# Issuing the mixing stages' small work one piece at a time between dense products

## The diff under test

Three new queues (`taps_`, `blocks`, `y_halves`) and a fourth for the outputs of the differential attention (`outs`) are served once per step. The convolution's two taps, its gate and its rounding into halves go into `taps_` as four entries, three ticks apart; the eight block sums of each compression go into `blocks` as four entries of two; the roundings of a branch's input go into `y_halves`. The rotary turn waits 5 ticks instead of 3, the gate turn 10 instead of 6, the compression's second product waits 6 ticks behind its activation, and the differential attention's outputs have seven places instead of four. Modulation rows are taken up at every third step instead of at each one. The three operations for lambda move up ahead of the keys.

```diff
+        small, turns, light, lows, taps_, outs = [], [], [], [], [], []
+        y_halves, blocks = [], []
...
         def step():
             tick[0] += 1
             run_later(turns, 1)
             run_later(lows, 1)
+            run_later(taps_, 1)
+            run_later(blocks, 1)
+            run_later(outs, 1)
+            run_later(y_halves, 1)
             run_later(small, 4)
-            run_later(light, 1)
+            if tick[0] % 3 == 0:
+                run_later(light, 1)
...
-                later(turns, 3, turn)
+                later(turns, 5, turn)
...
             def kp_add(w_, src, came):
                 b = GR.next()
-                u = add("block_pos", b=b.ap, kp=KP[w_], src=src, pos=..., came=came, free=b.free)
-                b.free = [DVE(u)]
-                kp_t[w_] = DVE(u)
+                turned = PE(add("block_turn", b=b.ap, src=src, came=came, free=b.free))
+                b.free = None
+
+                def block(j0, odd):
+                    u = add("block_pos", ..., came=[came, turned], j0=j0, odd=odd)
+                    if odd:
+                        kp_t[w_][j0] = DVE(u)
+                        if j0:
+                            b.free = [DVE(u)]
+                for n in range(4):
+                    later(blocks, 2 + 1 * n, lambda n=n: block(n // 2, n % 2))
...
                     def one_(j=j, jj=jj):
+                        while kp_t[w_][half] is None:
+                            run_later(blocks, 1, True)
...
-                    later(small, 2 if half == 0 else 0, one_)
+                    later(small, 7 if half == 0 else 0, one_)
...
+                def finish():
+                    u = add("phi2", parts=parts, came=a)
+                    cc_t[0] = evac(dst, src, [PE(u)])
+                    b.free = [cc_t[0]]
+                later(turns, 6, finish)
...
+            heads_out = [OB[:, k, :] for k in range(4)] + [MG[:, 6, k * P:k * P + P] for k in (1, 2, 3)]
+            of = [[] for _ in heads_out]
...
                 def s3():
-                    if i == 0:
-                        run_later(turns, force=True)
...
-                    later(turns, 3, scale)
+                    later(outs, 4, scale)
...
-                        later(turns, 5, turn)
+                        later(outs, 12, turn)
...
-                later(turns, 6, turn)
+                later(turns, 10, turn)
...
-            rope(r[0], KC, "kc", lambda d: kp_add(0, KC, d))
+            rope(r[0], KC, "kc", lambda d: later(turns, 4, lambda: kp_add(0, KC, d)))
...
-            kp_add(1, VC, vc_t)
+            later(turns, 4, lambda: kp_add(1, VC, vc_t))
...
+                    run_later(taps_, force=True)
                     u = add("conv", ...)
-                    u2 = add("conv_taps", ...)
                     b.free = gs_free[0] = [DVE(u)]
-                    ab_free[c % 2] = [DVE(u2)]
-                    y_ks.append(split(GG, YH[:, c, :], YL[:, c, :], [DVE(u2)], [stored[0], *diff_end]))
+                    def tap(by, back, ...):
+                        add("conv_tap", cv=GS[1], acc=GG, tap=taps[:, by:by + 1], back=back, came=came)
+                    def gated(c=c, ab_t=ab_t):
+                        u2 = add("conv_gate", acc=GG, ab=MG[:, c % 2, :], ab_t=ab_t)
+                        ab_free[c % 2] = [DVE(u2)]
+                        conv_t[0] = DVE(u2)
+                    def halves(c=c):
+                        y_ks.append(split(GG, YH[:, c, :], YL[:, c, :], [conv_t[0]], [stored[0], *diff_end]))
+                    for n, fn in enumerate((lambda tap=tap: tap(1, 1), lambda tap=tap: tap(0, 2), gated, halves)):
+                        later(taps_, 1 + 3 * n, fn)
...
-                y_ks = [split(Y[:, c, :], YH[:, c, :], YL[:, c, :], [y_t[key]], [yt]) for c in range(4)]
+                y_ks = []
+                for c in range(4):
+                    later(y_halves, 1 + 3 * c, lambda c=c, ...: y_ks.append(
+                        split(Y[:, c, :], YH[:, c, :], YL[:, c, :], [came], [free])))
```

More of the change, by code:

```diff
@@ L426, in build @@
         tab, prm = (s_ct, 16), (s_pt, 16)
-        small, turns, light, lows = [], [], [], []
+        small, turns, light, lows, taps_, outs = [], [], [], [], [], []
+        y_halves, blocks = [], []
         tick = [0]
@@ L451, in finish_bg @@
                 tick[0] += 1
-                for queue in (turns, small, light):
+                for queue in (turns, outs, small, light):
                     run_later(queue, 1)
-            run_later(turns, force=True)
+            for queue in (turns, outs):
+                run_later(queue, force=True)
         def step():
@@ L741, in mix @@
             rope_chunks("dq", DQ)
+            u = add("lam_dots", lb=LB, sc=OB[:, 0, :], lam=LAM, came=(s_lam, 16))
+            a = evac(LAM[:, 2:4], LAM[:, 0:2], [DVE(u)], ACT.Exp)
+            lam_t = DVE(add("lam_end", lam=LAM, came=a, init=LAM_INIT[l]))
             rope_chunks("dk", DK)
@@ L749, in mix @@
                 p.done(t)
-            u = add("lam_dots", lb=LB, sc=OB[:, 0, :], lam=LAM, came=(s_lam, 16))
-            a = evac(LAM[:, 2:4], LAM[:, 0:2], [DVE(u)], ACT.Exp)
-            lam_t = DVE(add("lam_end", lam=LAM, came=a, init=LAM_INIT[l]))
             KP = [MG[:, 2 + 2 * i:4 + 2 * i, :].rearrange("p a n -> p (a n)")[:, 0:992].rearrange("p (j g n) -> p j g n", j=16, g=2)
@@ L760, in mix @@
             cc_t = [None]
-            kp_t = [None, None]
+            kp_t = [[None, None], [None, None]]
             def kp_add(w_, src, came):
                 b = GR.next()
-                u = add("block_pos", b=b.ap, kp=KP[w_], src=src, pos=Q(("pos", l))[:, w_ * 16:w_ * 16 + 16], came=came, free=b.free)
-                b.free = [DVE(u)]
-                kp_t[w_] = DVE(u)
+                turned = PE(add("block_turn", b=b.ap, src=src, came=came, free=b.free))
+                b.free = None
+                def block(j0, odd):
+                    u = add("block_pos", b=b.ap, kp=KP[w_], src=src, pos=Q(("pos", l))[:, w_ * 16:w_ * 16 + 16], came=[came, turned], j0=j0, odd=odd)
+                    if odd:
[4 more added lines that the diff above has]
+                    later(blocks, 2 + 1 * n, lambda n=n: block(n // 2, n % 2))
             def phi_panel(w_, half):
@@ L775, in one_ @@
                     def one_(j=j, jj=jj):
+                        while kp_t[w_][half] is None:
+                            run_later(blocks, 1, True)
                         u = add("phi", out=b.ap[:, 0:2 * NCMP], w=p.v[:, j, :], x=KP[w_][:, jj, :, :].rearrange("p g n -> p (g n)"),
-                                first=jj == 0, last=jj == 15, weights=p.w, kp=kp_t[w_], free=b.free if jj == 0 else [], end=j == 7)
+                                first=jj == 0, last=jj == 15, weights=p.w, kp=kp_t[w_][half], free=b.free if jj == 0 else [], end=j == 7)
                         if j == 7:
@@ L787, in second_layer @@
                 if w_ == 0:
-                    u = add("phi2", parts=[(b.ap[g * 64:g * 64 + 64, 0:NCMP], Q(("w2k", l)), h_[g]) for g in range(2)], came=a)
-                    cc_t[0] = evac(KCP[:, 0:NCMP], b.ap[:, 0:NCMP], [PE(u)])
-                else:
-                    u = add("phi2", parts=[(b.ap[0:NCMP, 64 * g:64 * g + 64], h_[g], Q(("w2v", l))) for g in range(2)], came=a)
-                    cc_t[0] = evac(VCP[0:NCMP, :], b.ap[0:NCMP, 0:P], [PE(u)])
-                b.free = [cc_t[0]]
+                    parts, dst, src = [(b.ap[g * 64:g * 64 + 64, 0:NCMP], Q(("w2k", l)), h_[g]) for g in range(2)], KCP[:, 0:NCMP], b.ap[:, 0:NCMP]
+                else:
+                    parts, dst, src = [(b.ap[0:NCMP, 64 * g:64 * g + 64], h_[g], Q(("w2v", l))) for g in range(2)], VCP[0:NCMP, :], b.ap[0:NCMP, 0:P]
+                def finish():
[3 more added lines that the diff above has]
+                later(turns, 6, finish)
             y_t = {}
@@ L799, in mix @@
             SA[0].free = SA[0].free + SA[1].free
-            ptf, of = [[], []], [[]]
+            ptf = [[], []]
+            heads_out = [OB[:, k, :] for k in range(4)] + [MG[:, 6, k * P:k * P + P] for k in (1, 2, 3)]
+            of = [[] for _ in heads_out]
             turn_no, strip, held = [0], [0, PB, PBY[0], PBY[1]], []
@@ L850, in diff_item @@
                 z = {}
+                mine = [(4 * h + k) % 7 for k in range(4)]
+                o = heads_out[mine[i]]
                 def s1():
@@ L867, in s3 @@
                     u = add("diff_out", b=b.ap[:, 0:P], p=PTB[j], v=DV[:, :, h * P:h * P + P], n=i + 1, came=z["t"], v_t=dv_t,
-                            free=b.free, o=OB[:, i, :], o_free=of[0], ss=stat(), rr=stat(), rs=rs)
+                            free=b.free, o=o, o_free=of[mine[i]], ss=stat(), rr=stat(), rs=rs)
                     ptf[j] = [PE(u)]
@@ L872, in scale @@
                     def scale():
-                        z["o"] = DVE(add("diff_scale", o=OB[:, i, :], rs=rs, by=1.0 - LAM_INIT[l], came=[POOL(u), ACT_(u)]))
-                    later(turns, 3, scale)
```

(46 more changed lines are left out.)

## What the kernel has to compute

```python
def token_mixing(x, ...):
    z = x @ w_in
    a_b, a_c, a_v, d_q, d_k, d_v, n_q, n_kv, n_g, m_g = split(z)
    y_a = a_b * causal_dwconv(a_c * a_v, conv_a_w)          # three taps, 512 channels
    dq, dk = partial_rope(d_q), partial_rope(d_k)
    y_b = diff_attention(dq, dk, d_v, lam, ...)             # 4 heads, two softmaxes each
    kc_c = gelu((blocks(kc) + pos) @ phi_w1[0]) @ phi_w2[0] # 31 blocks of 32 tokens
    vc_c = gelu((blocks(vc) + pos) @ phi_w1[1]) @ phi_w2[1]
    y_c = g0 * attn(nq, kc_c, vc_c) + g1 * attn(nq, ks, vs) + g2 * attn(nq, kw, vw)
    merged = sum(sigmoid(m_g[i]) * (y_i @ w_branch[i]) for i, y_i in enumerate((y_a, y_b, y_c)))
    return merged @ w_o
```

## Baseline

| | before |
|---|---|
| median of 3 runs | 3805.39 us (3802.48 to 3807.57) |
| profiled execution, its own time / span | 3807.61 / 3805.7 us |
| PE busy | 3601.1 us (95%) |
| PE weight loads busy | 2873.6 us (76%) |
| DVE busy | 2054.5 us (54%) |
| ACT busy | 1424.5 us (37%) |
| mean granted TensorE clock | 0.976 |
| chain that ended last | PE 72%, DVE 16%, ACT 8%, issue 2% |

### Profiler output for the unedited kernel

How to read it: one execution, slowest core, us unless ns; L and a number is a source line. 1 busy time by engine, 2 the same in 40 slices (tenths; PEclk the granted TensorE clock), 3 DMA queues, 4 the chain that set the end, 5 groups by cost and what they waited for, 6 DMA issues and landing times.

```text
span 3805.7 us, 49049 instructions
## 1 busy us (share of the span) xinstructions
PE 3601.1 (95%) x19338; PEld 2873.6 (76%) x19338; DVE 2054.5 (54%) x3664; ACT 1424.5 (37%) x2210; POOL 151.5 (4%) x270
## 2 busy tenths in 40 slices
PE   8889999999999899999999889899999989899999
PEld 6666677787776666778777766788888889677887
DVE  4645666777766466667886555522222442654333
ACT  3345642443134456334423244321212242643222
POOL 0000000000000000000000100100000131000000
PEclk9999999999999999999999899999999999999999
DMA  4111233334531212333344200012121111112322
GB/s 172 62 57 66 67 122 133 117 121 158 174 112 52 73 66 72 128 124 138 133 177 144 74 23 12 34 51 71 54 74 48 65 60 58 69 53 72 105 94 83
DMA packets 65942, 339.95 MB, mean 89 GB/s; under 512 B 6832, under 2 KB 8368, under 8 KB 39984
## 3 DMA queue, kind: packets, MB, share of 16 engines
q1 hardware_dynamic: 65712, 336.82, 25.3%
HBM read 328.40 MB, written 8.39 MB: 88 GB/s over the span
## 4 chain that ended last, share of the span: by engine, by line
PE 72%; DVE 16%; ACT 8%; issue 2%; DMA 1%; POOL 0%; DVEq 0%; ACTq 0%; SPq 0%; POOLq 0%
PE ps L1818 21%; PE ps L1819 21%; PE ps L1820 21%; DVE wl L2086 4%; PE ps L1807 4%; PE ps L1954 2%; ACT wh L1973 2%; PE ps L1827 2%; DVE junk L2131 2%; DVE ha L2094 1%; DVE tt L2094 1%; DVE hl L2094 1%; DVE pb L2321 1%; DVE u L2086 1%; PE ps L1834 1%
## 5 line engine op out<-in xcount | busy, mean ns | idle before, releaser
L2086 DVE TENSOR_TENSOR wl<-raw,wh 128x2048 fp32r<-128x2048 f32 (+2 forms) x275 | 545.4, 1983 | 386.2 <-ACT wh L1973 368.1
L1973 ACT ACTIVATE wh<-raw 128x2048 fp32r<-128x2048 f32 (+2 forms) x275 | 457.2, 1662 | 758.9 <-PE ps L1820 755.1
L1818 PE MATMUL ps<-hh,wh 128*128 128x512 f32 (+1 forms) x1184 | 428.0, 361 | 13.6 <-DVE hl L2094 9.1
L1819 PE MATMUL ps<-hl,wh 128*128 128x512 f32 (+1 forms) x1184 | 422.1, 357 | 0.0
L1820 PE MATMUL ps<-hh,wl 128*128 128x512 f32 (+1 forms) x1184 | 422.0, 356 | 0.0
L1818 PE MATMUL ps<-xhb,wh 128*128 128x512 f32 x848 | 376.6, 444 | 13.9 <-DVE xlb L2086 13.7
L1819 PE MATMUL ps<-xlb,wh 128*128 128x512 f32 x848 | 344.0, 406 | 0.0
L1820 PE MATMUL ps<-xhb,wl 128*128 128x512 f32 x848 | 342.7, 404 | 0.0
L1818 PE MATMUL ps<-xha,wh 128*128 128x512 f32 x704 | 280.2, 398 | 9.4 <-DVE xla L2086 5.1
L1819 PE MATMUL ps<-xla,wh 128*128 128x512 f32 x704 | 278.0, 395 | 0.0
L1820 PE MATMUL ps<-xha,wl 128*128 128x512 f32 x704 | 278.0, 395 | 0.0
(11 more groups left out here) (302 smaller groups left out, 6887.5 us busy)
## 6 DMA issues: line engine op xcount, KB each, us to landing
raw<-in_wts SPq DMA_DIRECT2D x199, 1024.0 KB, 4.8
lt<-in_wts SPq DMA_DIRECT2D x110, 512.0 KB, 3.5
raw<-in_wts SPq DMA_DIRECT2D x44, 512.0 KB, 3.5
raw<-in_wts SPq DMA_DIRECT2D x28, 448.0 KB, 3.2
x_scratch<-xt SPq DMA_DIRECT2D x3, 2048.0 KB, 11.1
xt<-x_scratch SPq DMA_DIRECT2D x3, 2048.0 KB, 7.9
oe<-in_relb SPq DMA_DIRECT2D x16, 384.0 KB, 3.5
bt<-in_big SPq DMA_DIRECT2D x1, 2688.0 KB, 9.3
```

The lines of the kernel that those rows point to most:

```text
L1818: T.matmul(u.out, u.sh, u.mh, start=u.first, stop=False)
L1819: T.matmul(u.out, u.sh, u.ml, start=False, stop=False)
L1973: A.activation(u.h, u.raw, ACT.Copy).then_inc(*act.inc())
L2086: V.tensor_tensor(o_, a, b, op).then_inc(*dve.inc())
```

## Forecast, written ahead of the run

TensorE was taken as the limit in the mixing stages, idling behind ScalarE and VectorE. Recovered idle time of 23 us plus 6 us of clock made 29 us: 3805 - 29 = 3776 us, range 3745 to 3803.

## Measured

The edit saved 2.2% of the run time.

The changed kernel took 3720.56 us (median of 4 runs, 3718.92 to 3724.49), the kernel before in the same comparison 3804.88 us (3802.48 to 3807.57): ratio 0.9779, 95% interval 0.9767 to 0.9791.

The account below looks back on a forecast made before the run.

Parts of the forecast that it names:

- The recovered share of idle time: Two mixing stages: 23 us of TensorE's 41.7 us idle in four hundred-microsecond stretches with the attention inside taken as recovered.
- The waits of scores: First mixing stage: 8.2 us of score products waiting for VectorE to empty their bank, to vanish only in part.
- Modulation rows: Down projection: a 16-product panel issues five rows instead of eight, the rest forced in lumps of 6.0 us; nothing booked.
- The clock: First 200 us: a third, 6 us, of some 19 us lost to the 0.905 clock returns through denser work.
- The rotary wait: First mixing stage: TensorE's 6.6 us of waits for the rotary eviction should nearly vanish.
- the strongest way to be slower: Row lumps delay some twelve down-projection panels' splits by 6 us each, half reaching TensorE; mixing waits return: 3841 us; slower 0.07.

## Looking back

### Why the prediction fell short

The main cause of the measured 84 us is that TensorE, whose matmuls stand in the program's order, no longer waits behind lumps of small work on VectorE and ScalarE in the two mixing stages: its idle time there fell by 53.5 us (74.6 to 21.1 us), and with fewer gaps its granted clock rose from 0.96 and 0.98 to 0.99, while the same matmuls took 29.5 us less of busy time. Undoing the convolution's spacing cost 28.0 us, undoing the rows' 27.8 us, issuing the small products early 22.2 us, putting the roundings in a lump 5.7 us; all four undone together gave the old time back to within 5 us (3801.0 against 3805.9 us).

29 us were forecast, 23 us of idle time and 6 us of clock. The direction and the mechanism, waits taken away with no work removed, were right for all but the rotary product. The steps that failed:

- **The recovered share of idle time.** The prediction took 41.7 us of idle time in four stretches of 100 us and booked 23 us of it. The two mixing stages as a whole had 74.6 us, and 53.5 us of that went. In four stretches of 100 us at about the same places of the changed kernel, 5.8 us are left. Both the base and the share were too small.
- **The waits of scores "only in part, since attention keeps its own chain".** They were the largest item and vanished almost whole (8.2 to 0.8 us in the first layer). VectorE's order shows why for the longest of them, 4.7 us: ahead of the emptying of a score bank stood the convolution's four steps, a weight split of 2.29 us and four modulation rows. None of this is attention's chain. With the convolution put back in a lump alone, stalls of 3.6, 2.8 and 2.3 us came back. Another 2.8 us of the 8.2 stood at the attention's start and stayed away (0.8 us) with all four parts undone; behind it were most likely lambda's operations, which the changed kernel issues earlier.
- **Modulation rows.** They were booked at nothing, and looked at only as a risk in the down projection. In the mixing they are worth 27.8 us undone from the changed kernel and 20.6 us applied alone to the kernel before: four rows on successive steps are 3.2 us of VectorE, and in one place the attention's product behind them waited 2.46 us. The feared lumps in the down projection cost nothing that shows: the feed-forward layer between the mixings took 435.4 us before and 434.6 us after.
- **The clock.** Booked at 6 us, a third of what two of the four stretches, 200 us, seemed to lose; measured 29.5 us of busy time over both stages, with 75.1 us at the lower level before and 13.7 us after, half of that difference being 30.7 us. The Trainium skill, "TensorE: Matmul & The Clock Gate", Part 1, names two levels, 1.2 and 2.4 GHz, and says that throttled is the default and "activity releases the throttle". The trace agrees in that both levels occur and the lower one follows idleness: at 250 to 300 us of the kernel before TensorE was idle for 8.3 us and had a mean of 0.83, and at 288 to 296 us, behind a stall of 4.66 us, it was busy throughout at 0.50; at 250 to 300 us of the changed kernel it was never idle and had 1.00.
- **The rotary wait.** It was listed among those that nearly vanish, with 6.6 us in the first layer. Of that 5.5 us stands at 29.6 us, behind the very first pair of products, where the second rotary forces the first one's turn whatever its delay; it is 6.0 us after, since ScalarE reaches that eviction only behind a wait of 8.66 us for a load. All rotary waits of both mixings together did not shrink at all, 11.9 us before and 13.4 us after. The group as a whole, rotary, block, compression and gate products, is nonetheless worth the 22.2 us above.

The outcome that was named as the strongest way to be slower, lumps of rows that delay the splits of the down projection, did not occur.

### What to carry to other kernels

Where every engine runs in program order, read each stall of the limiting engine backwards through the *order* of the engine that released it: what stood ahead of the releasing instruction is what to space out, whether or not it has anything to do with the wait by name. A low-priority filler taken up at each step is a lump as soon as several stand ready; thin it out to the rate that is needed. Price idle time of the whole stage, not of its worst slices, and add the clock that comes back with it: here 0.55 us of busy time (29.5 / 53.5) for each us of idle time, over the whole change.

### What the hardware showed beside it

The clock's loss does not follow idle time alone. At 100 to 200 us the kernel before had 13.0 us idle and a clock of 0.91; with the small products issued early again in the changed kernel there were 9.5 us idle and 1.00. Over both mixing stages the extra busy time for one us of extra idle time was 0.64 us with the convolution in a lump (10.9 / 17.1), 0.51 with the rows at each step (8.1 / 15.8), 0.49 with the products early (6.2 / 12.6) and 0.16 with the roundings in a lump (0.7 / 4.5). Not all of this is the clock: by the clock records, half of the added time at the lower level explains at most 8.5, 5.1, 5.1 and 0.0 us of these 10.9, 8.1, 6.2 and 0.7 us. What in the pattern of gaps decides it was not tried.
